# Summing the levels of a triangular inverse: an identity product in PSUM and a ScalarE copy in place of a VectorE addition

## The chip, the cores and the metric

The kernel runs on all 8 cores of one Trainium2 chip, each core with its own half of one prompt and 16 sample sequences. The metric is device time in microseconds (us) of the slowest core. A core has TensorE (PE in the rows), VectorE (DVE), ScalarE (ACT), GpSimd (POOL) and SyncE (SP). Each engine works through its own instructions in order and waits at semaphores.

## What is computed

One decoder layer: an input projection feeds a convolution group, a gated delta rule with 8 heads, and attention into a memory; their outputs go through an output projection and a layer norm. The change concerns the delta rule, which is evaluated in chunks and needs the inverse of a unit lower triangular matrix for each chunk and head:

```python
m = jnp.where(strict, jnp.einsum("bnhik,bnhjk->bnhij", kb, k) * decay, 0.0)
eye = jnp.eye(c, dtype=jnp.float32)
tinv = lax.linalg.triangular_solve(eye + m, jnp.broadcast_to(eye, m.shape),
                                   left_side=True, lower=True, unit_diagonal=True)
u0 = tinv @ (v * beta[..., None])
w = tinv @ (kb * jnp.exp(gcum)[..., None])
```

The kernel works on tiles of 128 tokens. A tile's inverse is put together from the inverses of its two 64 x 64 diagonal blocks, and these come from repeated squaring: with P and Q the block (with its sign) and its transpose, Y0 = I + P, and level k makes Y(k) = Y(k-1) + Q(k)^T Y(k-1) while P and Q are squared. Five levels give the inverse.

## The kernel before

The first and longest phase (to about 990 us) handles 17 "heads" n = 0 to 16 one after the other: eight heads of the first half of the prompt, eight of the core's own half (n from 8, with about twice the projection work), and the sample tokens (n = 16). Each head is a block of 24 slots j = 0 to 23. All engines are written as loops over the same slots, and the order within a slot is that of the code; it is the only thing that sets the order of work on an engine.

In a slot TensorE does, in this order: a step of the recurrence over the 8 tiles of the two heads before ("hop", lines 660 to 685: three steps r = 0, 1, 2 a tile, two heads in turn); its share of the input projection (L713, 4 matmuls with 345 columns a slot for n under 8, 8 after that; L731 for the convolution group); and a step of the inverse of head n (L746 to L843). The table `A_AT` gives the slots of that: L0 in slot 11 squares P0 and Q0 (L807, 32 small products), L1 to L5 in slots 12 to 16 hold the levels, W and X in slots 18 and 20 join the two diagonal blocks.

A level k on TensorE is: wait for ScalarE's copy of Q(k); square P into PSUM bank 5 (L816, k under 4) and Q into bank 6 (L821, k under 5), each as 16 products of 64 x 64 blocks; wait for Y(k-1); and 16 products Q(k)^T Y(k-1) into bank 7 (L829). One slot later ScalarE copies banks 5 and 6 to SBUF as P(k+1) and Q(k+1) (L985, L987), and VectorE adds bank 7 and Y(k-1) into Y(k) (L1176, a tile of 128 x 512). So VectorE has 5 additions a head, 85 in all. ScalarE also copies the hop's results (L932, L938, L943) and starts the short convolution of each projection chunk (L927, L961).

VectorE's other work: the short convolutions (L1196, 3 of 342 columns a chunk), the hop (L1098, L1107), and the taps of the long convolution (L1248, 120 of 1024 columns, 1.39 us each on average). The table `C_TAP` puts the taps in slots 87 to 120, 139 to 172, 191 to 224 and 243 to 327, counted from the first slot. With 24 slots a block, the level slots (12 to 16) of heads 3, 5, 7 and 9 to 12 have taps beside them; those of the others have none, or only the last two (head 2).

Semaphores `s_aPE`, `s_aD`, `s_aS`, `s_aG` count the steps of the inverse on TensorE, VectorE, ScalarE and GpSimd; the tables `A_PE`, `A_DVE`, `A_ACT`, `A_POOL` say which count stands for which step.

Of the kernel before, what the change touches and what calls it, by code (L numbers as in the profile page):

```python
# [10 lines left out]
ALU = mybir.AluOpType  # L11
# [42 lines left out]
def build_nc():  # L54
# [99 lines left out]
    with ExitStack() as es:  # L154
# [192 lines left out]
        def third(n):  # L347
            return (n + 2) % 3
# [34 lines left out]
        for n in range(17):  # L383
            own_ = n >= 8
            for tab, parts in ((A_PE, ["N", "D", "T", "G"] + ["Aq"] * own_ + ["Qt", "P1", "Q1"]
                                + [x + str(k + (x != "Y")) for k in range(1, 6) for x in "PQY" if (x == "Y") or (x == "P" and k < 4) or (x == "Q" and k < 5)] + ["W", "X1", "X"]),
                               (A_DVE, ["c", "T", "P0"] + ["aq"] * own_ + ["Y%d" % k for k in range(1, 6)]),
                               (A_ACT, ["D", "Q0", "P1", "Q1", "P2", "Q2", "P3", "Q3", "P4", "Q4", "Q5", "W", "X1", "Xc", "X"]),
                               (A_POOL, ["n", "decC", "Y0"])):
                for x in parts:  # L390
                    tab[n, x] = len(tab) + 1
# [70 lines left out]
        def bt_no(n, t):  # L462
            return 8 * (n // 2) + t + 1
# [81 lines left out]
        with nc.Block() as block:  # L545
# [63 lines left out]
            def _(e):  # L609
# [39 lines left out]
                for b in range(-2, 18):  # L649
                    for j in range(24):  # L650
# [13 lines left out]
                        if r == 1:  # L664
                            e.wait_ge(s_rb[L], bt_no(n, t))
                            if t == 0:
                                e.wait_ge(s_aS, A_ACT[n, "X"])
                                e.wait_ge(s_aD, A_DVE[n, "Y5"])
                                if n == 1:

                                    e.wait_ge(s_stA, 2)
                                    e.wait_ge(s_gp, 2)
                                if 2 <= n < 8:
                                    e.wait_ge(s_sf[L], bt_no(n, t) - 1)
                            e.matmul(out=bank[0:64, 128:256], lhsT=X11[third(n)][:, t, :], rhs=rbf[L][0:64, :], start=True, stop=True)
                            e.matmul(out=bank[64:128, 128:256], lhsT=XD[third(n)][:, t, :], rhs=rbf[L][:], start=True, stop=True).then_inc(s_um[L], 1)
# [117 lines left out]
                        elif what == "Qt":  # L794
                            e.wait_ge(s_aD, A_DVE[n, "P0"])
                            bk = psb[7].bitcast(BF)
                            for t in range(8):
                                ins = e.transpose(out=bk[:, 128 * t:128 * t + 128], in_=P0[:, t, :], identity=ident_b)
                            ins.then_inc(s_aPE, 1)
                        elif what == "L0":  # L800

                            e.wait_ge(s_aS, A_ACT[n, "Q0"])
                            e.wait_ge(s_aD, A_DVE[n, "aq"] if n >= 8 else A_DVE[n, "P0"])
                            for bank, l, q in ((5, Q0, P0), (6, P0, Q0)):
                                for t in range(8):
                                    for i in (0, 64):
                                        ins = e.matmul(out=psb[bank][i:i + 64, 64 * t:64 * t + 64], lhsT=l[i:i + 64, t, i:i + 64], rhs=q[i:i + 64, t, i:i + 64], start=True, stop=True)  # L807
                                ins.then_inc(s_aPE, 1)
                        elif what and what[0] == "L":
                            k = int(what[1])  # L810
                            P, Q, Y = Pb[k % 2], Qb[k % 2], Yb[(k - 1) % 2]
                            e.wait_ge(s_aS, A_ACT[n, "Q%d" % k])
                            if k < 4:
                                for t in range(8):
                                    for i in (0, 64):
                                        ins = e.matmul(out=psb[5][i:i + 64, 64 * t:64 * t + 64], lhsT=Q[i:i + 64, t, :], rhs=P[i:i + 64, t, :], start=True, stop=True)  # L816
                                ins.then_inc(s_aPE, 1)
                            if k < 5:
                                for t in range(8):
                                    for i in (0, 64):  # L820
                                        ins = e.matmul(out=psb[6][i:i + 64, 64 * t:64 * t + 64], lhsT=P[i:i + 64, t, :], rhs=Q[i:i + 64, t, :], start=True, stop=True)  # L821
                                ins.then_inc(s_aPE, 1)
                            if k == 1:
                                e.wait_ge(s_aG, A_POOL[n, "Y0"])
                            else:
                                e.wait_ge(s_aD, A_DVE[n, "Y%d" % (k - 1)])
                            for t in range(8):
                                for i in (0, 64):
                                    ins = e.matmul(out=psb[7][i:i + 64, 64 * t:64 * t + 64], lhsT=Q[i:i + 64, t, :], rhs=Y[i:i + 64, t, :], start=True, stop=True)  # L829
                            ins.then_inc(s_aPE, 1)  # L830
                        elif what == "W":

                            e.wait_ge(s_aD, A_DVE[n, "Y5"])
                            for t in range(8):
                                ins = e.matmul(out=psb[7][0:64, 64 * t:64 * t + 64], lhsT=Q0[64:128, t, 0:64], rhs=XD[third(n)][64:128, t, :], start=True, stop=True)
                            ins.then_inc(s_aPE, 1)
                            for t in range(8):
                                ins = e.matmul(out=psb[6][0:64, 64 * t:64 * t + 64], lhsT=XD[third(n)][0:64, t, :], rhs=ident_b[0:64, 0:64], start=True, stop=True)
                            ins.then_inc(s_aPE, 1)
                        elif what == "X":  # L840
                            e.wait_ge(s_aS, A_ACT[n, "X1"])
                            for t in range(8):
                                ins = e.matmul(out=psb[7][0:64, 64 * t:64 * t + 64], lhsT=X1T[:, t, :], rhs=Wb[:, t, :], start=True, stop=True)  # L843
                            ins.then_inc(s_aPE, 1)
# [15 lines left out]
            def _(e):  # L860
# [30 lines left out]
                for b in range(-2, 18):  # L891
                    for j in range(24):
# [85 lines left out]
                        elif what == "Qt":  # L978
                            e.wait_ge(s_aPE, A_PE[n, "Qt"])
                            e.copy(out=Q0[:].rearrange("p t n -> p (t n)"), in_=psb[7].bitcast(BF)[:, 0:1024]).then_inc(s_aS, 1)  # L980
                        elif what and what[0] == "L" and what != "L5":
                            k = int(what[1]) + 1
                            if k < 5:
                                e.wait_ge(s_aPE, A_PE[n, "P%d" % k])
                                e.copy(out=Pb[k % 2][:].rearrange("p t n -> p (t n)"), in_=psb[5]).then_inc(s_aS, 1)  # L985
                            e.wait_ge(s_aPE, A_PE[n, "Q%d" % k])
                            e.copy(out=Qb[k % 2][:].rearrange("p t n -> p (t n)"), in_=psb[6]).then_inc(s_aS, 1)  # L987
                        elif what == "W":
                            e.wait_ge(s_aPE, A_PE[n, "W"])
                            e.copy(out=Wb[:].rearrange("p t n -> p (t n)"), in_=psb[7][0:64, :]).then_inc(s_aS, 1)  # L990
# [1 line left out]
                            e.copy(out=X1T[:].rearrange("p t n -> p (t n)"), in_=psb[6][0:64, :]).then_inc(s_aS, 1)  # L992
                            if n >= 3:
                                e.wait_ge(s_um[(n - 3) % 2], bt_no(n - 3, 7))
                            e.copy(out=X11[third(n)][:], in_=XD[third(n)][0:64, :, :]).then_inc(s_aS, 1)
                        elif what == "X":

# [25 lines left out]
            def _(e):  # L1023
# [59 lines left out]
                for b in range(-2, 18):  # L1083
                    for j in range(24):
# [69 lines left out]
                        elif what == "Aq":  # L1154
# [8 lines left out]
                            for half_ in range(2):  # L1163
                                ins = e.tensor_tensor(out=aq_half(n, half_), in0=v3(psb[5 + half_]), in1=decT[:, 4 * half_:4 * half_ + 4, :], op=ALU.mult)
                            ins.then_inc(s_aD, 1)
                        elif what and what[0] == "L" and what != "L0":
                            k = int(what[1])
                            e.wait_ge(s_aPE, A_PE[n, "Y%d" % k])
                            if k == 1:
                                e.wait_ge(s_aG, A_POOL[n, "Y0"])  # L1170
                            else:
                                e.wait_ge(s_aD, A_DVE[n, "Y%d" % (k - 1)])
                            if k == 5 and n >= 3:
                                e.wait_ge(s_um[(n - 3) % 2], bt_no(n - 3, 7))
                            Yn = XD[third(n)] if k == 5 else Yb[k % 2]
                            e.tensor_tensor(out=Yn[:].rearrange("p t n -> p (t n)"), in0=psb[7], in1=Yb[(k - 1) % 2][:].rearrange("p t n -> p (t n)"), op=ALU.add).then_inc(s_aD, 1)  # L1176

                        for c in P_END.get(prev(b, j, 2), []):
                            if c[0] == 17:
# [94 lines left out]
            def _(e):  # L1274
# [14 lines left out]
                for b in range(-2, 18):  # L1289
                    for j in range(24):  # L1290
# [34 lines left out]
                        if what == "G":  # L1325
                            e.wait_ge(s_aD, A_DVE[n, "P0"])
                            if n:
                                e.wait_ge(s_aD, A_DVE[n - 1, "Y5"])
                                e.wait_ge(s_aPE, A_PE[n - 1, "Y5"])

                            e.wait_ge(s_aG, A_POOL[n, "decC"])
# [846 lines left out]
```

## Time and profile before

| | us |
|---|---|
| median of 3 runs (1340.74 to 1412.34) | 1343.38 |
| time of the profiled execution | 1348.57 |
| its span on core 7, the slowest | 1347.0 |
| spans of the 8 cores | 1329.0 to 1347.0 |
| TensorE busy in the span | 1074.6 (80%) |
| VectorE busy | 845.4 (63%) |
| ScalarE busy | 600.8 (45%) |
| GpSimd busy | 591.6 (44%) |

The profile counts an engine as busy from an instruction's start to its end. TensorE's matmuls overlap, so that a group of 16 can be busy for 0.44 us although one lasts 0.19 us. "Granted clock" is the clock that the chip gave TensorE, as a share of 2.4 GHz; it has two levels, 1.2 and 2.4 GHz, and a stretch's number is a mean.

### The profile page before, as it was taken

To read this page: it belongs to the slowest core of one execution; us is meant where nothing else is said; L and a number is where in the kernel's file an instruction comes from. 1 tells how busy PE (TensorE), PEld (TensorE's weight loads), DVE (VectorE), ACT (ScalarE), POOL (GpSimd) and SP (SyncE) were. 2 spreads that over 40 slices of the span, in tenths; PEclk is the share of its full clock that TensorE was granted. 3 is DMA by queue.
4 is the path that set the end of the run, shared out by engine and by line. 5 is a ranking of instruction groups with operands and counts; after the bars stand their busy time and mean duration, and the time that the engine had idled before them with its cause. 6 is when DMAs were issued, how large, how long until landed. Compare 5 with 4: busy or idle time off the path is not lost. (4 is left out here: it accounts for less than half of the span.)

```text
span 1347.0 us, 33114 instructions; the slowest of 8 cores (1329.0 to 1347.0 us)
## 1 busy us (share of the span) xinstructions
PE 1074.6 (80%) x11252; PEld 640.2 (48%) x11252; DVE 845.4 (63%) x1593; ACT 600.8 (45%) x1420; POOL 591.6 (44%) x629
## 2 busy tenths in 40 slices
PE   1677996797779788978788899999866788499994
PEld 0445553454446455645455555555643445244442
DVE  0244448967975898486788867664541464457777
ACT  0343553453435344444455555655442455323333
POOL 2032147865882966278342423424311001346653
PEclk9787898798789899999899999999987899699998
DMA  9991131032114112422132221422465848967772
GB/s 139 156 139 18 18 65 17 18 49 42 18 24 67 33 33 40 67 42 37 33 55 38 41 49 33 84 52 34 80 115 93 144 88 156 195 203 231 242 227 115
DMA packets 56067, 112.18 MB, mean 83 GB/s; under 512 B 21072, under 2 KB 35792, under 8 KB 53072
## 3 DMA queue, kind: packets, MB, share of 16 engines
q0 software_dynamic: 23712, 66.79, 30.6%
q1 hardware_dynamic: 32192, 43.28, 10.9%
q8 instruction: 95, 1.56, 0.5%
q14 instruction: 68, 0.56, 0.1%
HBM read 156.38 MB, written 21.07 MB: 132 GB/s over the span
## 5 line engine op out<-in xcount | busy, mean ns | idle before, releaser
L713 PE MATMUL ps<-t 128*128 128x345 bf16 (+3 forms) x2496 | 496.8, 343 | 59.2 <-DMA t<-xp 35.3
L713 PEld LDWEIGHTS ps<-t 128*128 128x128 bf16 x2496 | 233.8, 103 | 204.2 <-issue 68.6
L1196 DVE SCALAR_TENSOR_TENSOR t<-ps,t 128x342 f32<-128x342 f32 (+1 forms) x360 | 204.8, 569 | 97.2 <-ACT t L927 81.2
L1248 DVE SCALAR_TENSOR_TENSOR t<-t 128x1024 f32<-128x1024 f32 x120 | 166.5, 1388 | 5.0
L210 POOL DMA_DIRECT2D t<-w_blk x76 | 45.1, 593 | 258.2 <-PE ps L713 154.9
L1660 PE MATMUL ps<-t 128*128 128x512 bf16 x576 | 133.4, 387 | 3.7 <-DVE t L1845 3.7
L1355 POOL TENSOR_TENSOR t<-t 128x342 bf16<-128x342 bf16 (+1 forms) x72 | 58.9, 819 | 157.1 <-ACT t L961 140.2
L1375 POOL TENSOR_SCALAR t<-t 128x128 f32<-128x128 f32 x120 | 109.3, 911 | 12.6 <-POOL t L1377 10.3
L1176 DVE TENSOR_TENSOR t<-ps,t 128x512 bf16<-128x512 f32 x85 | 58.7, 690 | 75.7 <-PE ps L829 73.9
L927 ACT ACTIVATE t<-ps,t 128x342 f32<-128x342 f32 (+1 forms) x120 | 66.1, 551 | 86.5 <-PE ps L713 86.0
L943 ACT CAST t<-t 128x128 bf16<-128x128 f32 x128 | 38.6, 301 | 142.5 <-DVE t L1107 115.9
L1377 POOL TENSOR_TENSOR t<-t 128x128 f32<-128x128 f32 x120 | 82.8, 690 | 18.1 <-POOL t L1375 0.4
L1660 PEld LDWEIGHTS ps<-t 128*128 128x128 bf16 x576 | 54.6, 99 | 70.3 <-issue 9.5
L961 ACT ACTIVATE t<-t 128x342 bf16<-128x342 f32 (+1 forms) x120 | 59.0, 491 | 59.7 <-DVE t L1196 59.3
L660 PE MATMUL ps<-t 128*128 128x128 bf16 x120 | 27.8, 232 | 69.4 <-ACT t L943 69.1
L731 PE MATMUL ps<-t 128*128 128x394 bf16 x384 | 78.7, 338 | 2.2 <-DVE t L1229 2.2
L228 PE MATMUL ps<-t 128*128 128x384 bf16 x384 | 70.5, 339 | 5.4 <-PEq L545 5.4
L1107 DVE SCALAR_TENSOR_TENSOR t<-t,ps 128x128 f32<-128x128 f32 x120 | 40.9, 340 | 43.6 <-PE ps L685 28.2
L1080 DVE TENSOR_TENSOR t<-ps,t 128x1024 bf16<-128x1024 bf16 x34 | 41.4, 1217 | 35.2 <-PE ps L782 18.4
L1389 POOL TENSOR_TENSOR t<-t 128x2 f32<-128x2 f32 x32 | 22.3, 701 | 77.0 <-DVE t L1256 77.0
L228 PEld LDWEIGHTS ps<-t 128*128 128x128 bf16 x384 | 38.6, 102 | 36.4 <-issue 14.7
L1338 POOL TENSOR_TENSOR t<-t 64x512 bf16<-64x512 bf16 x34 | 44.4, 1307 | 24.5 <-DVE t L1153 21.2
(254 smaller groups left out, 2042.6 us busy)
## 6 DMA issues: line engine op xcount, KB each, us to landing
t<-w_blk POOLq DMA_DIRECT2D x76, 512.0 KB, 5.5
t<-xres SPq DMA_DIRECT2D x18, 512.0 KB, 5.3
t<-sdelta SPq DMA_DIRECT2D x16, 512.0 KB, 6.5
odelta_s<-t SPq DMA_DIRECT2D x16, 512.0 KB, 4.0
y<-t SPq DMA_DIRECT2D x8, 1024.0 KB, 4.7
t<-w_out POOLq DMA_DIRECT2D x3, 2048.0 KB, 27.8
t<-xo POOLq DMA_DIRECT2D x2, 2364.0 KB, 68.4
t<-ck POOLq DMA_DIRECT2D x4, 1024.0 KB, 9.2
```

What stands on the lines that cost most here:

```text
L228: ins = e.matmul(out=psb[bank][:, 0:n], lhsT=wt(w)[:, k, :], rhs=xO[:, k, c0:c0 + n], start=k == 0, stop=k == 15)
L713: ins = e.matmul(out=psb[ci % 2][:, 0:n_], lhsT=wt(w)[:, k, :], rhs=m[:, k, c0:c0 + n_], start=k == 0, stop=k == 15)
L731: ins = e.matmul(out=psb[4][:, 0:w], lhsT=wt(("C", c, x))[:, k, :], rhs=xO[:, k, c0:c0 + w], start=k == 0, stop=k == 15)
L927: e.activation(out=acc[CONVN[c] % 2][:, 0:w], in_=bk[:, 3:3 + w], func=AF.Copy, scale=pv[:, PV_QW + 4 * fc + 3:PV_QW + 4 * fc + 4]).then_i ...
L961: e.activation(out=dst[:, 342 * jj:342 * jj + w], in_=acc[CONVN[c] % 2][:, 0:w], func=AF.Silu).then_inc(s_sil, 1)
L1176: e.tensor_tensor(out=Yn[:].rearrange("p t n -> p (t n)"), in0=psb[7], in1=Yb[(k - 1) % 2][:].rearrange("p t n -> p (t n)"), op=ALU.add).t ...
L1196: ins = e.scalar_tensor_tensor(out=av[:, 0:w], in0=bk[:, q:q + w], scalar=pv[:, PV_QW + 4 * fc + q:PV_QW + 4 * fc + q + 1], in1=av[:, 0:w] ...
L1248: o.inc(e.scalar_tensor_tensor(out=hv, in0=src, scalar=cw, in1=hv, op0=ALU.mult, op1=ALU.add))
L1355: e.tensor_tensor(out=dst[:, a0:a0 + w], in0=q[:, a0:a0 + w], in1=q[:, a0:a0 + w], op=ALU.mult).then_inc(s_sqr, 1)
L1375: o.inc(e.tensor_scalar(out=utap[:], in0=usamp[:, :, q:q + 8], scalar1=cw, scalar2=None, op0=ALU.mult))
L1377: ins = e.tensor_tensor(out=hs, in0=hs, in1=utap[:], op=ALU.add)
L1660: ins = e.matmul(out=psb[OB[u]][:], lhsT=mixT[:, k, 128 * ti:128 * ti + 128], rhs=wo[k // 4][:, k % 4, 512 * nb:512 * nb + 512], start=k = ...
```

## The change

The sum Y(k-1) + Q(k)^T Y(k-1) is made in PSUM. In each level TensorE first multiplies Y(k-1) by the 128 x 128 identity, all 512 columns at once, with start=True, and lets the 16 small products accumulate onto that (start=False). VectorE's addition is gone. ScalarE copies bank 7 to Y(k) as a third copy, behind those of P and Q, in the slot in which VectorE added. Waits for Y(k) are now on ScalarE's semaphore. The lines of the convolution on VectorE move from L1196 to L1193 and L1248 to L1245, those of TensorE by one.

```diff
@@ TensorE, level k
                             if k == 1:
                                 e.wait_ge(s_aG, A_POOL[n, "Y0"])
                             else:
-                                e.wait_ge(s_aD, A_DVE[n, "Y%d" % (k - 1)])
+                                e.wait_ge(s_aS, A_ACT[n, "Y%d" % (k - 1)])
+                            e.matmul(out=psb[7][:], lhsT=ident_b, rhs=Y[:].rearrange("p t n -> p (t n)"), start=True, stop=False)
                             for t in range(8):
                                 for i in (0, 64):
-                                    ins = e.matmul(out=psb[7][i:i + 64, 64 * t:64 * t + 64], lhsT=Q[i:i + 64, t, :], rhs=Y[i:i + 64, t, :], start=True, stop=True)
+                                    ins = e.matmul(out=psb[7][i:i + 64, 64 * t:64 * t + 64], lhsT=Q[i:i + 64, t, :], rhs=Y[i:i + 64, t, :], start=False, stop=t == 7)
                             ins.then_inc(s_aPE, 1)
@@ ScalarE, one slot later
-                        elif what and what[0] == "L" and what != "L5":
+                        elif what and what[0] == "L":
                             k = int(what[1]) + 1
                             if k < 5:
                                 e.wait_ge(s_aPE, A_PE[n, "P%d" % k])
                                 e.copy(out=Pb[k % 2][:].rearrange("p t n -> p (t n)"), in_=psb[5]).then_inc(s_aS, 1)
-                            e.wait_ge(s_aPE, A_PE[n, "Q%d" % k])
-                            e.copy(out=Qb[k % 2][:].rearrange("p t n -> p (t n)"), in_=psb[6]).then_inc(s_aS, 1)
+                            if k < 6:
+                                e.wait_ge(s_aPE, A_PE[n, "Q%d" % k])
+                                e.copy(out=Qb[k % 2][:].rearrange("p t n -> p (t n)"), in_=psb[6]).then_inc(s_aS, 1)
+                            if k > 1:
+                                e.wait_ge(s_aPE, A_PE[n, "Y%d" % (k - 1)])
+                                if k == 6 and n >= 3:
+                                    e.wait_ge(s_um[(n - 3) % 2], bt_no(n - 3, 7))
+                                Yn = XD[third(n)] if k == 6 else Yb[(k - 1) % 2]
+                                e.copy(out=Yn[:].rearrange("p t n -> p (t n)"), in_=psb[7]).then_inc(s_aS, 1)
@@ VectorE, one slot later
-                        elif what and what[0] == "L" and what != "L0":
-                            k = int(what[1])
-                            e.wait_ge(s_aPE, A_PE[n, "Y%d" % k])
...
-                            e.tensor_tensor(out=Yn[:].rearrange("p t n -> p (t n)"), in0=psb[7], in1=Yb[(k - 1) % 2][:].rearrange("p t n -> p (t n)"), op=ALU.add).then_inc(s_aD, 1)
```

On TensorE, levels 1 and 2 of head n = 15 before: the projection (L713), the two squarings (L816, L821), the Y products (L829), the hop (L660, L662, then L675, L676).

```order
L713 MATMUL ps<-t 128x384 x8
L816 MATMUL ps<-t 64x64 x16
L821 MATMUL ps<-t 64x64 x16
L829 MATMUL ps<-t 64x64 x16
L660 MATMUL ps<-t 128x128
L662 MATMUL ps<-t 128x128
L713 MATMUL ps<-t 128x384 x8
L816 MATMUL ps<-t 64x64 x16
L821 MATMUL ps<-t 64x64 x16
L829 MATMUL ps<-t 64x64 x16
L675 MATMUL ps<-t 64x128
```

The same place now, one line number lower for all but L660, L662 and L829:

```order
L712 MATMUL ps<-t 128x384 x8
L815 MATMUL ps<-t 64x64 x16
L820 MATMUL ps<-t 64x64 x16
L826 MATMUL ps<-t 128x512
L829 MATMUL ps<-t 64x64 x16
L660 MATMUL ps<-t 128x128
L662 MATMUL ps<-t 128x128
L712 MATMUL ps<-t 128x384 x8
L815 MATMUL ps<-t 64x64 x16
L820 MATMUL ps<-t 64x64 x16
L826 MATMUL ps<-t 128x512
L829 MATMUL ps<-t 64x64 x16
```

A product with 512 columns (L826) stands between the squaring of Q and the Y products in every level.

On VectorE, levels 2 to 5 of head n = 7 before: additions (L1176), short convolutions (L1196), taps (L1248) and the hop (L1098, L1107).

```order
L1098 SCALAR_TENSOR_TENSOR t<-ps,t 128x128
L1176 TENSOR_TENSOR t<-ps,t 128x512
L1196 SCALAR_TENSOR_TENSOR t<-ps,t 128x342 x2
L1248 SCALAR_TENSOR_TENSOR t<-t 128x1024
L1176 TENSOR_TENSOR t<-ps,t 128x512
L1196 SCALAR_TENSOR_TENSOR t<-ps,t 128x342
L1248 SCALAR_TENSOR_TENSOR t<-t 128x1024
L1176 TENSOR_TENSOR t<-ps,t 128x512
L1196 SCALAR_TENSOR_TENSOR t<-ps,t 128x342 x2
L1248 SCALAR_TENSOR_TENSOR t<-t 128x1024
L1107 SCALAR_TENSOR_TENSOR t<-t,ps 128x128
L1176 TENSOR_TENSOR t<-ps,t 128x512
```

The same place now:

```order
L1106 SCALAR_TENSOR_TENSOR t<-ps,t 128x128
L1193 SCALAR_TENSOR_TENSOR t<-ps,t 128x342 x2
L1245 SCALAR_TENSOR_TENSOR t<-t 128x1024
L1193 SCALAR_TENSOR_TENSOR t<-ps,t 128x342
L1245 SCALAR_TENSOR_TENSOR t<-t 128x1024
L1193 SCALAR_TENSOR_TENSOR t<-ps,t 128x342 x2
L1245 SCALAR_TENSOR_TENSOR t<-t 128x1024
L1115 SCALAR_TENSOR_TENSOR t<-t,ps 128x128
```

The additions are gone, and the rest keeps its order.

On ScalarE, levels 2 and 3 of head n = 15 before (P and Q copies L985, L987; a projection eviction L908; the hop L932, L938; L1020 a square for a norm):

```order
L1020 ACTIVATE t<-t 128x128
L908 ACTIVATE t<-ps 128x384
L985 CAST t<-ps 128x512
L987 CAST t<-ps 128x512
L932 ACTIVATE t<-ps,t 128x128
L938 ACTIVATE t<-ps,t 128x128
L985 CAST t<-ps 128x512
L987 CAST t<-ps 128x512
```

And now (L988 is the Q copy, L994 the Y copy, L1028 the square):

```order
L1028 ACTIVATE t<-t 128x128
L908 ACTIVATE t<-ps 128x384
L985 CAST t<-ps 128x512
L988 CAST t<-ps 128x512
L994 CAST t<-ps 128x512
L932 ACTIVATE t<-ps,t 128x128
L938 ACTIVATE t<-ps,t 128x128
L985 CAST t<-ps 128x512
L988 CAST t<-ps 128x512
L994 CAST t<-ps 128x512
```

A third copy stands behind each pair, ahead of the hop's copies of the next slot.

## Rows read from the trace of the kernel before

**Rows 1.** Busy time by stretch: start:end us, length, busy us of each engine, PEclk.

```profile
core 7: us, PE busy (x) PEld busy (x) DVE busy (x) ACT busy (x) POOL busy (x), PEclk, DMA share, GB/s
92.00:990.00 898.00, 759.29 (x8989) 474.56 (x8990) 628.20 (x1202) 439.40 (x1115) 447.66 (x502) 0.92 0.25 43
```

**Rows 2.** The same view, level stretches of heads 2 to 7, 9, 13, 15, 16.

```profile
192.00:202.00 10.00, 9.31 (x249) 6.43 (x250) 5.66 (x12) 6.34 (x14) 4.70 (x9) 1.00 0.86 132
245.00:258.00 13.00, 10.53 (x232) 6.94 (x227) 11.06 (x17) 7.38 (x16) 11.65 (x14) 0.74 0.25 43
296.00:309.00 13.00, 12.68 (x278) 8.42 (x277) 6.22 (x12) 7.43 (x17) 1.88 (x4) 1.00 0.54 84
348.00:362.00 14.00, 10.49 (x255) 7.31 (x256) 13.23 (x20) 7.38 (x17) 12.55 (x14) 0.88 0.24 40
...
461.00:479.00 18.00, 14.81 (x275) 9.76 (x276) 14.90 (x24) 8.82 (x23) 12.02 (x18) 0.81 0.18 31
...
591.00:606.00 15.00, 12.45 (x277) 8.29 (x277) 11.30 (x22) 9.28 (x26) 10.37 (x18) 1.00 0.20 37
...
825.00:839.00 14.00, 12.18 (x272) 8.04 (x272) 9.48 (x23) 9.83 (x29) 2.75 (x4) 1.00 0.24 41
...
931.00:944.00 13.00, 13.00 (x283) 8.59 (x282) 4.79 (x13) 8.29 (x22) 1.98 (x3) 1.00 0.26 44
975.00:990.00 15.00, 10.66 (x277) 8.40 (x275) 5.25 (x16) 7.49 (x21) 2.58 (x5) 0.89 0.54 98
```

**Rows 3.** Timeline, head 15's levels on TensorE: start, length, instruction, [idle before].

```profile
934.52 1.46 PE L713 MATMUL ps<-t 128*128 128x384 bf16 x8
935.92 0.44 PE L816 MATMUL ps<-t 64*64 64x64 bf16 x16
936.19 0.42 PE L821 MATMUL ps<-t 64*64 64x64 bf16 x16
936.45 0.42 PE L829 MATMUL ps<-t 64*64 64x64 bf16 x16
936.70 0.22 PE L675 MATMUL ps<-t 64*64 64x128 bf16 x1
...
938.43 0.44 PE L816 MATMUL ps<-t 64*64 64x64 bf16 x16
...
941.21 0.42 PE L829 MATMUL ps<-t 64*64 64x64 bf16 x16
941.56 0.23 PE L681 MATMUL ps<-t 128*128 128x128 bf16 x1
```

**Rows 4.** Timeline, TensorE in the output projection: a 512-column product alone, and 16.

```profile
1209.68 0.38 PE L1660 MATMUL ps<-t 128*128 128x512 bf16 x1
...
1210.40 3.63 PE L1660 MATMUL ps<-t 128*128 128x512 bf16 x16
```

**Rows 5.** Timeline, head 15's levels on ScalarE.

```profile
936.47 0.58 ACT L985 CAST t<-ps 128x512 bf16<-128x512 f32 x1
936.94 0.61 ACT L987 CAST t<-ps 128x512 bf16<-128x512 f32 x1
937.41 0.40 ACT L932 ACTIVATE t<-ps,t 128x128 bf16<-128x128 f32 x1
```

**Rows 6.** Timeline, head 7's last levels on VectorE, and the last Y products on TensorE.

```profile
477.18 0.69 DVE L1176 TENSOR_TENSOR t<-ps,t 128x512 bf16<-128x512 f32 x1
477.78 1.25 DVE L1196 SCALAR_TENSOR_TENSOR t<-ps,t 128x342 f32<-128x342 f32 x2
...
480.59 0.68 DVE L1176 TENSOR_TENSOR t<-ps,t 128x512 bf16<-128x512 f32 x1
...
478.07 0.44 PE L829 MATMUL ps<-t 64*64 64x64 bf16 x16
```

**Rows 7.** Groups by line: instruction, count | busy us, mean ns | idle before, releasers.

```profile
L1176 DVE TENSOR_TENSOR t<-ps,t 128x512 bf16<-128x512 f32 x85 | 58.7, 690 | 75.7 <-PE ps L829 73.9 <-issue 1.0
L987 ACT CAST t<-ps 128x512 bf16<-128x512 f32 x85 | 50.6, 595 | 3.4 <-PE ps L821 2.5 <-PE ps L829 0.9
```

**Rows 8.** Waits of TensorE: what waited for what: us in total, times, longest.

```profile
PE ps L660 <- ACT t L943: 69.1, 40, 6.9
...
PE ps L816 <- ACT t L987: 20.9, 13, 3.5
```

More of the change, by code:

```diff
@@ L386, in build_nc @@
                                 + [x + str(k + (x != "Y")) for k in range(1, 6) for x in "PQY" if (x == "Y") or (x == "P" and k < 4) or (x == "Q" and k < 5)] + ["W", "X1", "X"]),
-                               (A_DVE, ["c", "T", "P0"] + ["aq"] * own_ + ["Y%d" % k for k in range(1, 6)]),
-                               (A_ACT, ["D", "Q0", "P1", "Q1", "P2", "Q2", "P3", "Q3", "P4", "Q4", "Q5", "W", "X1", "Xc", "X"]),
+                               (A_DVE, ["c", "T", "P0"] + ["aq"] * own_),
+                               (A_ACT, ["D", "Q0", "P1", "Q1", "P2", "Q2", "Y1", "P3", "Q3", "Y2", "P4", "Q4", "Y3", "Q5", "Y4", "Y5", "W", "X1", "Xc", "X"]),
                                (A_POOL, ["n", "decC", "Y0"])):
@@ L667, in _ @@
                                 e.wait_ge(s_aS, A_ACT[n, "X"])
-                                e.wait_ge(s_aD, A_DVE[n, "Y5"])
                                 if n == 1:
@@ L825, in _ @@
                             else:
-                                e.wait_ge(s_aD, A_DVE[n, "Y%d" % (k - 1)])
+                                e.wait_ge(s_aS, A_ACT[n, "Y%d" % (k - 1)])
+                            e.matmul(out=psb[7][:], lhsT=ident_b, rhs=Y[:].rearrange("p t n -> p (t n)"), start=True, stop=False)
                             for t in range(8):
                                 for i in (0, 64):
-                                    ins = e.matmul(out=psb[7][i:i + 64, 64 * t:64 * t + 64], lhsT=Q[i:i + 64, t, :], rhs=Y[i:i + 64, t, :], start=True, stop=True)
+                                    ins = e.matmul(out=psb[7][i:i + 64, 64 * t:64 * t + 64], lhsT=Q[i:i + 64, t, :], rhs=Y[i:i + 64, t, :], start=False, stop=t == 7)
                             ins.then_inc(s_aPE, 1)
                         elif what == "W":
-                            e.wait_ge(s_aD, A_DVE[n, "Y5"])
+                            e.wait_ge(s_aS, A_ACT[n, "Y5"])
                             for t in range(8):
@@ L994, in _ @@
                                 e.wait_ge(s_um[(n - 3) % 2], bt_no(n - 3, 7))
+                            e.wait_ge(s_aS, A_ACT[n, "Y5"])
                             e.copy(out=X11[third(n)][:], in_=XD[third(n)][0:64, :, :]).then_inc(s_aS, 1)
@@ L1165, in _ @@
                             ins.then_inc(s_aD, 1)
-                        elif what and what[0] == "L" and what != "L0":
-                            k = int(what[1])
-                            e.wait_ge(s_aPE, A_PE[n, "Y%d" % k])
[L1169 to L1175, printed above, removed]
-                            e.tensor_tensor(out=Yn[:].rearrange("p t n -> p (t n)"), in0=psb[7], in1=Yb[(k - 1) % 2][:].rearrange("p t n -> p (t n)"), op=ALU.add).then_inc(s_aD, 1)
                         for c in P_END.get(prev(b, j, 2), []):
@@ L1327, in _ @@
                             if n:
-                                e.wait_ge(s_aD, A_DVE[n - 1, "Y5"])
+                                e.wait_ge(s_aS, A_ACT[n - 1, "Y5"])
                                 e.wait_ge(s_aPE, A_PE[n - 1, "Y5"])
```

## The prediction

> **What bounds the kernel now.** I read the busy time by stretch first, since the change touches only the first phase. Between 92 and 990 us TensorE is busy for 759 of 898 us and VectorE for 628 [rows 1]; neither is the bound throughout. So I cut out the stretches in which each head's levels run, one by one [rows 2]. Three kinds come out. Without taps beside them (heads 2, 4, 15) TensorE is busy for 9.31 of 10, 12.68 of 13 and 13.00 of 13 us, with VectorE near half: TensorE is the bound. With dense taps (heads 3, 5, 7) VectorE is busy for 11.06 of 13, 13.23 of 14 and 14.90 of 18 us, TensorE for 81, 75 and 82%. In between lie such heads as 9 (83% TensorE, 75% VectorE) and 16 (71% TensorE, VectorE 35%: the products and copies wait for each other). Head 13 has TensorE at 87%, and what is missing there is one wait ahead of level 1.
>
> The groups by line say the same of the addition itself: 85 of them, 58.7 us busy, but VectorE stood idle for 75.7 us just before them, 73.9 of that waiting for TensorE's Y products [rows 7]. Most additions are made by an engine that had nothing else to do.
>
> The timeline of head 15 shows a level slot with TensorE full: level 2 starts at 935.92 and level 3 at 938.43, 2.51 us a slot, in which hop and projection take about 1.7 and the three product groups 0.8 [rows 3]. The timeline of head 7 shows the other kind: TensorE's last Y products start at 478.07 and end at 478.51, and VectorE adds them only at 480.59, 2.1 us late [rows 6].
>
> **What is removed.** An addition takes 0.69 us, but the next instruction starts 0.60 us after it (477.18 to 477.78) [rows 6]. VectorE is given back 5 x 0.60 = 3.0 us a head, 51 us over 17 heads.
>
> **What is added on TensorE.** First the product with the identity. Sixteen products of 512 columns take 3.63 us where one alone takes 0.38, so one more costs (3.63 - 0.38) / 15 = 0.217 us [rows 4]. The Trainium skill (TensorE: Matmul & The Clock Gate, Back-to-back issue gap) gives about 131 ns for a 512-column matmul in a sustained stream with weight loads; by that figure the products would cost an estimated 85 x 0.131 = 11 us of TensorE, by the rows 85 x 0.217 = 18 us. The rows decide.
>
> Second, the way in and out of the 64 x 64 products. Within them one group follows the last by 0.25 us for 16 products (936.45 to 936.70, both on 64 x 64 tiles), but from the Y products to a full 128 x 128 product it takes 0.35 (941.21 to 941.56), so 0.10 more [rows 3]. The other way round: 8 projection products start at 934.52 and the squaring at 935.92, 1.40 later. Their own streaming is 8 x (1.46 - 0.33) / 7 = 1.29, with 0.33 us for one, the length of a group less its spacing; that leaves 0.11 [rows 3]. The identity product is 128 x 128 and stands between two 64 x 64 groups, so it pays both. Only level 5 has no squaring ahead of it, and its changes of tile size exist already. A level thus costs 0.217 + 0.20 = 0.42 us, the fifth 0.22, and a head 4 x 0.42 + 0.22 = 1.9 us, 32 us over 17 heads at the full clock. The bounds: nothing where TensorE waits anyway, and 1.9 plus another 1.1 (five products at half speed) where it is full and the clock low.
>
> **What is added on ScalarE.** A third copy like L987: 0.60 us long, with the next one 0.47 us behind (936.47, 936.94, 937.41) [rows 5]; 5 x 0.47 = 2.4 us a head, 40 us in all. In the fullest stretch shown, head 13's, ScalarE is busy for 9.83 of 14 us [rows 2]; with 2.4 more in a stretch that grows by 1.9 it is 12.2 of 15.9, 77%. The copy of Y comes last of three. The P copy starts about 0.55 us after the squaring (935.92 to 936.47), so Y is copied by about 0.55 + 3 x 0.47 + 0.13 = 2.1 us after the slot's first squaring, and needed after the next slot's two squarings, at 2.51 + 0.53 + 0.20 = 3.2 us. I put its cost at nothing; the projection of the next slot is the cover. In the dense slots with half the projection (n under 8) the cover is about 0.6 us less and still enough. What stands behind the new copy on ScalarE is the hop's copy (L932), which starts at 937.41 and would be 0.5 us later; TensorE needs it two slots on.
>
> **The sum.** I sort the 17 heads. (a) Nine heads with TensorE full in the levels, apart from at most the one wait ahead of level 1 (1, 2, 4, 6, 8, 12 to 15): the full 1.9 us each, +17. VectorE idles there, so what it is given back is worth nothing. (b) Five mixed heads (0, 9, 10, 11, 16): TensorE idles for 17% (head 9) to 29% (head 16) [rows 2]; between 0 and 1.9, I take 1.0, as both kinds of slot occur: +5. (c) Three heads with dense taps (3, 5, 7). VectorE ends the levels 2.1 us behind TensorE [rows 6] and bounds the slots that follow. It is given 3.0, but it cannot get ahead of TensorE, which ends 1.9 us later: its lag goes from 2.1 to 0 while the point that it follows moves by 1.9, so the gain is 0.2 us a head, at most 3.0 - 1.9 = 1.1. I take 0.5: -1.5. Sum +20.5 us on the profiled 1348.6, so 1369. The median of the runs is 5.2 us below that execution, which gives 1343.4 + 20.5 = 1364.
>
> **The rivals.**
>
> *VectorE's relief decides.* In the seven heads with taps beside their levels (3, 5, 7, 9 to 12) the tap slots are VectorE's, and TensorE's additions vanish in its idle time. TensorE waits for the hop's copy, mostly behind VectorE, for 69.1 us in 40 places [rows 8]; each of these could shrink. Worth 7 x 3.0 = 21 us if all else is free: 1322. Reaching 2% needs more, since the other ten heads would have to cost nothing and the relief to reach beyond the levels. Against it: in heads 3, 5 and 7 TensorE idles for only 2.5 to 3.5 us of the stretch [rows 2], and a single wait at a squaring can take 3.5 of that [rows 8], ahead of level 1 where no new product stands.
>
> *ScalarE becomes the bound of the levels.* TensorE already waits for the Q copy at a squaring for 20.9 us, 13 times, up to 3.5 [rows 8]. If the Y copy pushes back the hop's copies and the next Q copy in heads 8 to 16, every one of their 45 levels takes 0.47 us more than TensorE's own increase: +21 on +20.5, so 1385. It decides once ScalarE has more than a slot's time of work in a slot, about 2.9 us; three copies are 1.4 [rows 5], and with a hop copy or two and a projection eviction the slot has an estimated 2.0 to 2.5. For it: ScalarE is strictly in order, and its Y copy now waits for the last product of the slot. Against it: the waits of 20.9 us come mostly once a head, at level 1, where no Y copy stands ahead.
>
> *Every head pays in full.* All 17 heads at 1.9 us, plus half speed in those at a low clock (3, 5 and 7 with 0.74, 0.88, 0.81 [rows 2]) and no gain from VectorE: 32 + 3 = +35, so 1378.
>
> *The clock gives it back.* The granted clock is 0.92 over the phase [rows 1], and lowest in the stretches where TensorE idles most (0.74 with 10.53 of 13 us busy, against 1.00 with 12.68 of 13) [rows 2]. If the added work holds it up in part of them, a rise of 0.01 is 2 x 0.01 x 898 = 18 us less at half speed, or 9 us less work. A rise of 0.015 takes 13 us off: 1350. The Trainium skill (TensorE: Matmul & The Clock Gate, What's actually happening) has this as the rule: throttled is the default state, and activity releases it. Stretches with high and low clock agree with it, apart from head 9, which has 1.00 at 83% busy.
>
> **How the numbers follow.** Forecast 0.50; relief 0.15; ScalarE 0.15; all in full 0.12; clock 0.08. The predicted time is that of the forecast, 1364, with its own range of 1350 to 1376. About 2% is what a measurement of this kernel can tell from no change, 27 us, so the bounds are 1316.5 and 1370. Faster by that much needs the relief rival at twice its strength or a mechanism I don't see: 0.07. Slower: ScalarE 0.15, all in full 0.12, less a little of both, and a tail of the forecast: 0.30. Within: 0.63. The range, from half of the relief rival (1333) to the ScalarE rival, leaves about 0.15 outside: 1333 to 1387.
>
> **What would show it.** The product with the identity at about 0.22 us of stream and 0.10 on either side, level slots of head 15 that grow from 2.51 to about 2.9 us, and level stretches 1.9 us longer in the heads of kind (a). VectorE less busy by 51 to 59 us, and more idle by about as much. ScalarE's busy time up by about 45 us, with TensorE's wait at the squaring near 20.9 us; if it doubles, the ScalarE rival holds. In heads 3, 5 and 7 the distance from levels to levels unchanged within 1 us; if it shrinks by 3 us or more, the relief rival holds. The forecast is wrong if the idle time of TensorE in the heads of kind (a) takes up the new products, or if a wait shows up behind L994.

## The result and the profile after

The changed kernel takes 1350.2 us at the median against 1342.4, a ratio of 1.0063 (95% interval 1.0044 to 1.0081): 8.5 us more, less than the 2% that counts as a difference. All ratios leave out executions in which the cores of one die ran at a lower clock than the others, like the one of 1412.3 us before. The forecast had the sign, but with 20.5 us it was more than twice too large.

The head of the profile page of the changed kernel (span; then each engine's busy us, share of the span and instructions):

```profile
span 1348.5 us, 33114 instructions; the slowest of 8 cores (1336.5 to 1348.5 us)
...
PE 1087.9 (81%) x11251; PEld 652.2 (48%) x11337; DVE 793.5 (59%) x1508; ACT 642.4 (48%) x1505; POOL 589.8 (44%) x629
```

VectorE has 51.9 us less to do and ScalarE 41.6 more; both are near the forecast's terms. TensorE's sum is known less well, as this core's trace has only 17 of the 85 records of the new product.

The timeline of the same place as [rows 3], levels 2 to 4 of head 15, on TensorE (start, length, instruction, idle before); level 2 starts at 934.63, level 3 at 937.58, and level 4, which squares Q alone, at 940.53:

```profile
934.63 0.44 PE L815 MATMUL ps<-t 64*64 64x64 bf16 x16
934.91 0.42 PE L820 MATMUL ps<-t 64*64 64x64 bf16 x16
935.58 0.44 PE L829 MATMUL ps<-t 64*64 64x64 bf16 x16 [0.25 <-issue]
935.85 0.22 PE L674 MATMUL ps<-t 64*64 64x128 bf16 x1
...
937.58 0.44 PE L815 MATMUL ps<-t 64*64 64x64 bf16 x16
...
940.53 0.44 PE L820 MATMUL ps<-t 64*64 64x64 bf16 x16
940.90 0.39 PE L826 MATMUL ps<-t 128*128 128x512 bf16 x1
941.22 0.44 PE L829 MATMUL ps<-t 64*64 64x64 bf16 x16
```

From the squaring of Q to the Y products it is 0.67 us (934.91 to 935.58) where it was 0.26 [rows 3]: 0.41 more, as worked out (0.42). The product's own record is missing there, which is what the idle 0.25 us stands for. In level 4 it is seen: it starts 0.37 after the squaring, 0.11 later than the 0.26 of a group that stays on 64 x 64 tiles, and the Y products follow 0.32 after it, its 0.217 and another 0.10. The slot has grown from 2.51 to 2.95 us (934.63 to 937.58).

On ScalarE the third copy stands where the order put it:

```profile
935.19 0.58 ACT L985 CAST t<-ps 128x512 bf16<-128x512 f32 x1
935.65 0.60 ACT L988 CAST t<-ps 128x512 bf16<-128x512 f32 x1
936.13 0.62 ACT L994 CAST t<-ps 128x512 bf16<-128x512 f32 x1
936.61 0.40 ACT L932 ACTIVATE t<-ps,t 128x128 bf16<-128x128 f32 x1
```

The copies are 0.46 and 0.48 us apart, and the hop's copy (L932) stands behind all three.

TensorE's waits, which answer to [rows 8]:

```profile
PE ps L660 <- ACT t L943: 52.3, 30, 4.5
...
PE ps L815 <- ACT t L988: 21.0, 12, 3.4
```

The wait at the squaring is what it was (20.9 us before). The wait for the hop's copy of the state is 52.3 us on this core, where the slowest core before had 69.1; as a mean over the 8 cores it has fallen from 66.9 to 54.2. That is the first sign of what the forecast missed.

To see where in the program the time went I took from each core's timeline the length of every level stretch (first squaring L0 to the end of the last Y products) and of the rest up to the next head's, as means over 8 cores. These are sums over the heads in us:

```
                          levels (17)   rests (16)   both
before                      241.3        649.8      891.1
before, put together        240.5        644.1      884.6
changed                     268.2        626.9      895.1
```

The second row takes each head from one of two executions described below (`f3_tap_heads`, `f4_other_heads`), in which it was left as before. It shows how well one execution is known: the profiled execution of the kernel before took 6 us more than the median of its runs, and here it stands 6.5 us above the second row. The levels grew by 27 to 28 us, 1.6 a head. But the rests between them, in which nothing was added or taken away on TensorE, shrank by 17 to 23.

### The profile page after: what moved, and what is told of

Same layout as the page of the kernel before. It is cut to its first block and busy times, and to the rows that moved or that the text cites. A ratio compares the mean times of both kernels' runs of the same rounds, so it can differ in the third digit from the quotient of the medians.

```text
span 1348.5 us, 33114 instructions; the slowest of 8 cores (1336.5 to 1348.5 us)
## 1 busy us (share of the span) xinstructions
PE 1087.9 (81%) x11251; PEld 652.2 (48%) x11337; DVE 793.5 (59%) x1508; ACT 642.4 (48%) x1505; POOL 589.8 (44%) x629
## 5 line engine op out<-in xcount | busy, mean ns | idle before, releaser
L1193 DVE SCALAR_TENSOR_TENSOR t<-ps,t 128x342 f32<-128x342 f32 (+1 forms) x360 | 204.9, 570 | 183.4 <-ACT t L927 167.7
L1245 DVE SCALAR_TENSOR_TENSOR t<-t 128x1024 f32<-128x1024 f32 x120 | 164.7, 1373 | 5.1
L1374 POOL TENSOR_TENSOR t<-t 128x128 f32<-128x128 f32 x120 | 79.7, 664 | 18.1 <-POOL t L1372 0.4
L660 PE MATMUL ps<-t 128*128 128x128 bf16 x120 | 27.7, 231 | 52.4 <-ACT t L943 52.3
L994 ACT CAST t<-ps 128x512 bf16<-128x512 f32 x85 | 50.8, 597 | 19.6 <-PE ps L829 19.0
L1106 DVE SCALAR_TENSOR_TENSOR t<-ps,t 128x128 bf16<-128x128 f32 x120 | 41.4, 345 | 28.0 <-PE ps L662 16.1
L829 PE MATMUL ps<-t 64*64 64x64 bf16 x1360 | 39.3, 201 | 20.2 <-issue 16.8
```

The lines of the kernel that those rows point to most:

```text
L994: e.copy(out=Yn[:].rearrange("p t n -> p (t n)"), in_=psb[7]).then_inc(s_aS, 1)
L1193: ins = e.scalar_tensor_tensor(out=av[:, 0:w], in0=bk[:, q:q + w], scalar=pv[:, PV_QW + 4 * fc + q:PV_QW + 4 * fc + q + 1], in1=av[:, 0:w] ...
L1245: o.inc(e.scalar_tensor_tensor(out=hv, in0=src, scalar=cw, in1=hv, op0=ALU.mult, op1=ALU.add))
L1374: ins = e.tensor_tensor(out=hs, in0=hs, in1=utap[:], op=ALU.add)
```

## The experiments

All ratios are to the kernel before, with 95% intervals; one thousandth is 1.34 us.

### The product with the identity alone, and all but it

`e1_pe_only` puts the product into the kernel before, where the Y products overwrite it:

```diff
+e.matmul(out=psb[7][:], lhsT=ident_b, rhs=Y[:].rearrange("p t n -> p (t n)"), start=True, stop=True)
 for t in range(8):
     for i in (0, 64):
         ins = e.matmul(out=psb[7][i:i + 64, 64 * t:64 * t + 64], ..., start=True, stop=True)
```

> The kernel before with the identity product added on TensorE alone: it writes Y(k-1) to bank 7 and the Y products write over it (start=True), VectorE adds as before. Nothing is left out. The changed kernel took 7.9 us more (ratio 1.0063) where 20.5 were forecast; two things can be wrong. Theory A, VectorE's relief was worth more than the 1.5 us that the sum gave it: TensorE's price stands at its forecast, and here, with no relief at all, the time is 18 to 25 us over before (ratio 1.013 to 1.019). Theory B, TensorE's price is hidden in part by waits that exist anyway: the same 7 to 10 us as the whole change (ratio 1.005 to 1.008), with the rests between the levels shorter as they are there.

Measured: 1.0170 (1.0140 to 1.0201), 23 us over before (19 to 27). Theory A. TensorE's price is what the sum had in its kinds (a) and (b), 22 us. The levels are 268.5 us and the rests 641.2: the changed kernel has the same levels within 0.3, and its rests are 14.3 shorter. So what the exchange of VectorE's addition for ScalarE's copy is worth, 0.0107 or 14 us (10 to 19), lies in the rests.

`e2_no_identity` is the changed kernel without that product:

```diff
-e.matmul(out=psb[7][:], lhsT=ident_b, rhs=Y[:].rearrange("p t n -> p (t n)"), start=True, stop=False)
...
-ins = e.matmul(..., rhs=Y[i:i + 64, t, :], start=False, stop=t == 7)
+ins = e.matmul(..., rhs=Y[i:i + 64, t, :], start=True, stop=True)
```

> The changed kernel without the identity product: bank 7 holds only Q^T Y, ScalarE copies it, VectorE doesn't add. The sum of each level is left out, so the inverse is another matrix; the work is otherwise that of the changed kernel. It shows VectorE's relief and ScalarE's third copy together, with no price on TensorE. Theory A: 10 to 15 us under before (ratio 0.989 to 0.993). Theory B: 0 to 3 us under before (0.998 to 1.0).

Measured: 0.9868 (0.9841 to 0.9896), 18 us under before and more than theory A's 10 to 15. The levels are 239.8 us, 1.5 less than before; the rests are 630.6, 19.2 less (0.7 and 13.5 against the row that was put together). So here too what VectorE is given back is gained behind the levels, not in them.

### The same sum, copied out by VectorE

`e4_dve_copy` keeps the product and gives the copy to VectorE:

```diff
-e.copy(out=Yn[:].rearrange("p t n -> p (t n)"), in_=psb[7]).then_inc(s_aS, 1)    # ScalarE
+e.tensor_copy(out=Yn[:].rearrange("p t n -> p (t n)"), in_=psb[7]).then_inc(s_aD, 1)    # VectorE
```

> The changed kernel with the sum in PSUM, but copied out by VectorE in the slot of the old addition; ScalarE has its two copies as before. Same result. VectorE's copy from PSUM should last nearly what the addition did (0.69 us) or a little less, so its relief is 0 to 0.1 us a level. Theory A: 15 to 25 us over before, like the product alone. Theory B: 7 to 10 us over. If ScalarE's third copy costs something in the changed kernel (which the forecast put at nothing), this one gains that back: below the changed kernel's 1.0063.

Measured: 1.0142 (1.0120 to 1.0163), 19 us over before, as theory A said. VectorE's copy lasts 690 ns, as the addition did. Moving it to ScalarE is worth 0.0079, or 11 us (7 to 14), even though it makes ScalarE's queue longer.

### VectorE's time put back

`h1_dve_dummy` adds, at the place of each old addition in the changed kernel, a wait and an instruction of about the same length, with a wait of VectorE for its own last counted instruction (`o.wait()`); `h2_dve_wait` adds the wait alone:

```diff
+elif what and what[0] == "L" and what != "L0":
+    e.wait_ge(s_aPE, A_PE[n, "Y%s" % what[1]])
+    if (n, what) != (0, "L1"):                                   # h1 only
+        o.wait()                                                 # h1 only
+    o.inc(e.reduce_sum(out=scr[:], in_=cb[:, 0:512], axis=AX.X)) # h1 only
```

> The changed kernel with VectorE's time put back: at the place of each old addition VectorE waits for the Y products, as it did, and reduces 512 constant columns to one number that nobody reads (about 0.6 to 0.7 us). Same result. The product alone cost 22.8 us and the whole change 7.9 or 8.4, so about 15 us of relief are to be accounted for. If they are VectorE's freed time: 12 to 18 us over the changed kernel, 20 to 26 over before (ratio 1.015 to 1.019). If the relief is of another kind (the shorter way from the products over ScalarE to Y, or the clock), the time stays within 3 us of the changed kernel's: 1.004 to 1.0085.

> The changed kernel with only VectorE's wait put back: at the place of each old addition it waits for the Y products and does nothing. Same result. VectorE had stood idle for 73.9 us at these waits before. If the relief is the freed 0.6 us of work, this costs nothing: ratio 1.005 to 1.0075, as the changed kernel. If it is that VectorE can now run past the levels and start the convolution steps behind them early, the wait alone takes most of it back: 8 to 15 us over the changed kernel, ratio 1.012 to 1.018.

Measured: 1.0213 (1.0192 to 1.0234) with wait and work, 1.0077 (1.0057 to 1.0097) with the wait alone. The wait costs nothing that can be told from the changed kernel's 1.0063. The work costs 0.0150, 20 us (16 to 24), more than the 12 to 18 expected. The group by line, on core 6, shows that the stand-in lasts as long as the addition (690 ns) and has more idle time ahead of it than the addition had in [rows 7]:

```profile
L1179 DVE TENSOR_REDUCE t<-t 128x1 f32<-128x512 bf16 x85 | 58.2, 685 | 91.1 <-PE ps L830 89.9
```

The idle time of 75.7 us in [rows 7] had been read as a sign that the additions were nearly free. Here work with 91.1 us of idle time ahead of it costs 20 us.

The stand-in is dearer than what it stands for, though. `o.inc` counts it among the instructions that the next convolution step or tap waits for, and the addition wasn't counted. So the next step starts 0.79 us after it, where the addition had 0.60 [rows 6]; on core 0, the slowest:

```profile
481.39 0.69 DVE L1179 TENSOR_REDUCE t<-t 128x1 f32<-128x512 bf16 x1
482.18 0.57 DVE L1199 SCALAR_TENSOR_TENSOR t<-ps,t 128x342 f32<-128x342 f32 x1
```

That is so behind 65 of the 85, an estimated 12 us on top of the 52 that the additions held VectorE. The 20 us are therefore an upper value for the additions; by proportion they would cost an estimated 16.

The longest of TensorE's waits (us in total, times, longest), all on core 6. The kernel before:

```profile
PE ps L660 <- ACT t L943: 65.1, 38, 7.5
```

The product alone (`e1_pe_only`):

```profile
PE ps L660 <- ACT t L944: 59.7, 38, 5.0
```

The changed kernel, whose row stands above, has 52.3. VectorE's time put back (`h1_dve_dummy`):

```profile
PE ps L661 <- ACT t L944: 66.2, 40, 5.6
```

It falls by 12.8 us with the change and returns with VectorE's work. The chain is VectorE's state update, ScalarE's copy of it, TensorE's hop. As means over 8 cores the four are 66.9, 61.8, 54.2 and 64.7 us. The lengths place the cost: from the changed kernel to `h1_dve_dummy` the levels grow by 1.8 us and the rests by 20.5, and this wait, 10.5 us more, is half of that. The other half isn't traced to one wait. The largest growths are behind heads 7 (47.1 to 52.8), 3 (35.9 to 38.3), 10 (39.7 to 41.5) and 2 (41.0 to 42.6); but heads 8, 12 and 14 have 0.8 to 1.1 as well.

The kernel with the product alone and `h1_dve_dummy` differ by ScalarE's third copy and by the stand-in's extra 12 us on VectorE: 1.0213 against 1.0170, 6 us (1 to 11). So the third copy costs at most about that, and its own price isn't shown.

### Which level and which heads

With a switch new(n, k) for each head and level, `f1_level5` has the change where k == 5, `f2_levels1to4` where k < 5, `f3_tap_heads` where n is one of 3, 5, 7, 9 to 12, and `f4_other_heads` in the other ten heads:

```diff
-elif what and what[0] == "L" and what != "L0":
+elif what and what[0] == "L" and what != "L0" and not new(n, int(what[1])):    # VectorE adds
...
+if new(n, k):
+    e.matmul(out=psb[7][:], lhsT=ident_b, ..., start=True, stop=False)
...
+if k > 1 and new(n, k - 1):    # ScalarE copies bank 7
```

> The change in level 5 alone, in all heads: identity product, ScalarE's copy of Y(5), no fifth addition; levels 1 to 4 as before. Same result. The product alone cost 22.8 us in all, and leaving it out of the changed kernel gave 17.7 us under before, most of it in the stretches between the levels. Theory L5: the relief is that of the fifth addition, which VectorE makes after TensorE has left the levels and with taps and convolutions waiting behind it; here the product needs no change of tile size (0.22 us a head, 3.7 us). Then 8 to 12 us under before (ratio 0.991 to 0.994). Theory even: each addition is worth the same, a fifth of 17.7 us, and a fifth level costs up to 3.7: 0 to 2 us under before (0.9985 to 1.0).

> The change in levels 1 to 4 alone, in all heads; level 5 as before, added by VectorE. Same result. Theory L5: TensorE's price with the four changes of tile size and hardly any relief: 15 to 19 us over before (ratio 1.011 to 1.014). Theory even: 20 us of price less four fifths of the relief, 6 to 9 us over before (1.0045 to 1.0065).

Measured: level 5 alone 0.9975 (0.9945 to 1.0006), levels 1 to 4 alone 1.0101 (1.0068 to 1.0135). Neither theory holds as put: 3 us under before and 14 over. TensorE's forecast prices for the two are 3.7 and 28 of 32 us, or 3 and 20 when scaled to the 23 measured. What is left as relief less ScalarE's copy is an estimated 6 us in level 5 and 7 in the four others together, each known to about 4 us. By these the fifth addition is worth more than one of the others, some three to four times as much, but not all of the relief. It is the one that VectorE makes when TensorE has left the levels.

> The change in the seven heads with taps of the long convolution beside their levels (3, 5, 7, 9 to 12); the other ten as before. Same result. Theory taps: VectorE's relief lies in these heads alone, and TensorE has idle time there, so 17 us of relief against 7 x 1.9 = 13 us of price, of which a part is hidden: 5 to 9 us under before (ratio 0.993 to 0.996). Theory spread: relief and price are spread over all heads, 7/17 of the whole change: 3 us over before (1.002).

> The other half of the split: the change in the ten heads without taps beside their levels (0, 1, 2, 4, 6, 8, 13 to 16), the seven others as before. Same result. Theory taps: the full price and no relief, 10 x 1.4 to 10 x 1.9 us over before, 14 to 19 us (ratio 1.010 to 1.014). Theory spread: 10/17 of the whole change, 5 us over before (1.0035).

Measured: 0.9994 (0.9978 to 1.0010) and 1.0084 (1.0060 to 1.0108). In the seven tap heads the change costs nothing, between the two theories; in the ten others it costs 11 us, a little less than theory taps has it. What price and relief make up these two is less clear. The lengths of levels and rests in `e1_pe_only`, against the heads left as before in these two runs, put the product's price at 6 us in the seven (13 at the forecast's 1.9 a head) and at 19 in the ten: while VectorE still adds, more than half of it is hidden in the tap heads, as theory taps had it, and none in the others. By that price the relief less ScalarE's copy is 7 us in the seven and 8 in the ten. Read the other way, from `e2_no_identity`, the relief less the copy is 12 and 3, and the product put on top of it costs 11 and 14. Two executions of the same work differ by 3 to 4 us in such sums, so the share of the tap heads in the 14 us of net relief is known no better than 7 to 12.

### Without the change of tile size, and a version that beats both

`e3_id64` makes the identity product on two 64 x 64 tiles side by side:

```diff
-e.matmul(out=psb[7][:], lhsT=ident_b, rhs=Y[:].rearrange("p t n -> p (t n)"), start=True, stop=False)
+for i in (0, 64):
+    e.matmul(out=psb[7][i:i + 64, :], lhsT=ident_b[i:i + 64, i:i + 64], rhs=Y[i:i + 64, :, :].rearrange("p t n -> p (t n)"), start=True, stop=False)
```

> The changed kernel with the identity product as two products on 64 x 64 tiles (rows and columns 0 to 63 and 64 to 127, 512 columns each, side by side), so that TensorE doesn't change its tile size twice in levels 1 to 4. Same result. If the change of tile size costs the 0.10 us a time that the rows of before gave, 17 x 4 x 0.20 = 13.6 us leave the level stretches, and 7 to 13 us the time: ratio 0.996 to 1.001. If the two tiles stream one after the other in place of side by side, each level is 0.217 longer instead, and the time is that of the changed kernel or up to 5 us more.

Measured: 0.9966 (0.9943 to 0.9989), 13 us under the changed kernel and 4.6 under before. Its timeline on core 6, a level of head 15:

```profile
911.33 0.44 PE L815 MATMUL ps<-t 64*64 64x64 bf16 x16
911.60 0.42 PE L820 MATMUL ps<-t 64*64 64x64 bf16 x16
911.85 0.38 PE L827 MATMUL ps<-t 64*64 64x512 bf16 x2
911.86 0.52 PEld L830 LDWEIGHTS ps<-t 64*64 64x64 bf16 x16
912.07 0.41 PE L830 MATMUL ps<-t 64*64 64x64 bf16 x16
...
913.94 0.44 PE L815 MATMUL ps<-t 64*64 64x64 bf16 x16
```

Both products together are 0.38 us long, as one alone was, and the Y products follow 0.22 us after their start: they stream side by side and the 0.20 us of a level are gone (0.47 from the squaring of Q to the Y products, against 0.67). 17 x 4 x 0.20 = 13.6 us were to be gained, and 13 were. The weight loads (PEld) show what a change of tile size holds up. Here the first weights of the Y products are loaded 0.01 us after the product's start, 0.21 ahead of the first Y product. In the changed kernel, level 4 of head 15, they come 0.31 after the product's start and 0.01 ahead of the Y products:

```profile
940.90 0.39 PE L826 MATMUL ps<-t 128*128 128x512 bf16 x1
941.21 0.33 PEld L829 LDWEIGHTS ps<-t 64*64 64x64 bf16 x16 [0.23 <-issue]
941.22 0.44 PE L829 MATMUL ps<-t 64*64 64x64 bf16 x16
```

The Trainium skill (TensorEngine Tiling (Array Packing), Key Properties) says that a change of tiling mode drains TensorE, while going to another tile of the same mode doesn't. The trace agrees, with 0.10 us at each change. The run changes the size of the weight load along with the tile size, and does not tell the two apart.

`g1_id64_mix` has that product too, and leaves heads 1, 6, 8, 11, 12, 13 and 15 as before in levels 1 to 4:

```diff
+return n not in (1, 6, 8, 11, 12, 13, 15) or k == 5
```

> A version meant to beat both: the identity product on 64 x 64 tiles (which took 13 us off the changed kernel, to 0.9966), and the change left out in levels 1 to 4 of the heads that gained nothing by it (1, 6, 8, 11, 12, 13, 15; level 5 has it in all heads, as the run with level 5 alone was 0.9975). Same result. If prices and reliefs add up head by head: 2 to 4 us under the 64 x 64 version, 7 to 9 under before (ratio 0.9935 to 0.995). If not, it is the same as that version, 0.996 to 0.998.

Measured: 0.9935 (0.9920 to 0.9951), 9 us under before, as the sum of prices and reliefs said. Against `e3_id64` it is 4 us less (0.0031, interval 0.0003 to 0.0059), barely clear of nothing.

## Why the prediction was right or wrong

**TensorE's price held.** "0.217 + 0.20 = 0.42 us" for a level is 0.41 in the trace of head 15, the slot has 2.95 us where about 2.9 was said, and the product alone costs 23 us (19 to 27) where kinds (a) and (b) had 22. The row's 0.217 us is what stands between the groups (0.32 less 0.10).

**VectorE's relief is the step that failed.** The sum had it in part (c) alone, three heads at a net 0.5 us, and said of kind (a): "VectorE idles there, so what it is given back is worth nothing". The mixed heads of kind (b) were priced for TensorE alone too. Measured, the exchange of addition for copy gives back 14 us net of the copy, and putting VectorE's time back costs 20, which bounds it from above. By the lengths of levels and rests, kind by kind (us, forecast beside measured; the product from `e1_pe_only` against the row that was put together, the exchange from `e1_pe_only` to the changed kernel):

```
                     product alone        exchange        both together
(a) nine heads         +17, +15.4         0, -5.7          +17, +9.7
(b) five heads          +5, +6.4          0, -6.3           +5, +0.1
(c) three heads          -, +3.4          -, -2.8         -1.5, +0.6
```

Each of these is known to some 2 to 4 us. The product's price is near the forecast, part (c) is too, and what is missing is the relief in kinds (a) and (b), 12 us.

The reason is where the forecast looked. It read the bound of each head from the level stretch [rows 2], in which VectorE does idle in kind (a), and stopped at its end. The rests behind tell another story. These are the stretches behind the levels of head 2, of kind (a), and of head 7, of kind (c), in the kernel before, in the same view as [rows 2]:

```profile
202.00:245.00 43.00, 28.17 (x217) 16.28 (x216) 38.13 (x53) 14.24 (x29) 31.89 (x31) 0.76 0.08 14
479.00:530.00 51.00, 42.70 (x314) 24.91 (x312) 46.75 (x74) 20.33 (x53) 41.87 (x46) 0.97 0.19 32
```

VectorE is busy for 89% and 92% of them, TensorE for 66% and 84%. Work that VectorE no longer does in the levels lets it start on these sooner, and TensorE's waits for the hop's copy get shorter. The fifth addition is the plainest case, as it comes one slot behind TensorE's last Y products, outside the stretch that was read.

The forecast's own sign for the relief rival, three heads of kind (c) that shrink by 3 us or more, did not show. From levels to levels heads 3, 5 and 7 changed by -0.8, 0.0 and -2.3 us against the profiled execution before, and by -0.3, +0.7 and +0.2 against `f4_other_heads`, where they were left as before.

**The relief rival** had the mechanism right (the wait for the state's copy, [rows 8]), and perhaps a part of its condition: of the product's 13 us in the tap heads it could hide more than half (`e1_pe_only`) or 2 us (from `e2_no_identity`), but not all. Its size is right by luck. It put 21 us into the seven tap heads; putting VectorE's time back costs 16 us there and 6 in the others by the lengths of levels and rests, and the ten others pay their 19 us for the product.

**ScalarE's copy was put at nothing.** The runs bound it at 6 us (1 to 11), and as that figure holds the stand-in's extra time on VectorE, nothing is possible too. The wait at the squaring did not grow, so it isn't the ScalarE rival's way. In the changed kernel ScalarE stands idle for 19.0 us in 22 places ahead of this copy, waiting for the Y products, with the hop's copies behind it in its queue; whether that costs TensorE anything was not tried.

**Do the terms add up?** 23 us for the product less 14 for the exchange is the measured 8.5, but this is no test, since the 14 is the difference of the same two runs. A test is the exchange without the product, `e2_no_identity`: 18 us under before. With the product's 23 that makes 5 us (0 to 11), which agrees with 8.5.

**The clock** takes a small part. In the phase of the levels the eight cores of the kernel before had TensorE at the lower level, 1.2 GHz, for a mean of 139.5 us, those of the changed kernel 127.0, the product alone 125.4. Two profiled executions that differ only by a wait of VectorE, the changed kernel and `h2_dve_wait`, had 127.0 and 107.9 us at 1.2 GHz, and the phase ended 3.8 us earlier in the second; by that reading, 12.5 us less are worth 2 to 3 us, an estimate. No run separates it; the product alone has as little time at 1.2 GHz, so it isn't the missing term. The clock rival had named 1350 us, which is what was measured, but for a rise of 0.015 of the granted clock and the full price on TensorE. The rise was 0.007 (12.5 us of 893 from half to full speed), and the miss lies elsewhere: its number came by luck.

## What to carry to other kernels

Idle time in front of an instruction doesn't make it free: ask what stands behind it in its queue once the wait is over, and follow that to the next place where the busiest engine waits for it. Read the bound of the stretch behind the change, and not only of the one that it stands in. To price it, put an instruction of the same length and with the same wait in its place; that costs one run. See to it that the next instruction starts as soon behind the stand-in as behind the original, or the number is only a bound. When a product is put in PSUM ahead of small tiled ones, give it their tile shape.

## What was not expected of the hardware

Two 64 x 64 products of 512 columns on opposite corners of the array last 0.38 us together, no longer than one 128 x 128 product of 512 columns (0.39). The identity product cost 13 us less in that form, over half of its whole price of 23, though it does the same copy.
